# A two-block transformer layer on one core: the first projections from operands split in two, and modulation sums on two engines, summed as rows

### What is the reference?

```python
cond = jax.nn.silu(c)                            # c: (1, 1024)
mod = cond @ w_ada[l] + b_ada[l]                 # w_ada: 1024 x 6144, once for each block
shift1, scale1, gate1, shift2, scale2, gate2 = ...split(mod, 6)
hmix = _rmsnorm(x, norm_mix_w[l]) * (1.0 + scale1) + shift1
proj = hmix @ w_in[l]                            # 1024 x 3600
cb, cc, cx, nq, nk, nv, gqkv, gz, ga, gb = jnp.split(proj, split_at, axis=-1)
y_conv = cb * _dwconv(cc * cx, conv_a_w[l])
y_na = _neighbourhood_attention(nq, nk, nv, na_rpb[l])
y_gdn = _gdn_mixer(gqkv, gz, ga, gb, ...)
...
```

### What was edited?

- In the projections the tokens and the weights are split: ScalarE rounds a piece of weights (up to 128x512 elements) to float32r, VectorE makes the remainder, and TensorE makes three products (high by high, high by low, low by high) in place of one float32 product. Three slots hold the pieces. The tokens are scaled and split once, at the head of `stage_proj1`. Items with tokens on the partitions take a piece for all four token tiles before the next.
- Two of the first eight chunks and two of every five later ones are summed by GpSimd: one product of the whole chunk with the condition, then three additions that halve it. GpSimd also issues the later loads, in the same order of work.
- Each later chunk is summed over the partitions by one product with the ones stationary, which gives a row of 256; ScalarE copies it and sends it to the columns of `mod_raw` by two small DMAs.
- The chunks' slots and sums lie in `extra`, `OG` and `YT`, the raw tokens in `G`.

```diff
+    def mod_on_pool(self, j):
+
+        return j in (1, 4) if j < MGROUP else j % 5 in (1, 3)
+
...
         if j >= MSLOTS:
-            eng.wait_ge(self.m_acc, j - MSLOTS + 1)
+            eng.wait_ge(*self.mod_accumulated(j - MSLOTS))
...
+    def mod_accumulate_halving(self, pool, j):
+
+        link = self.pool_link.on(pool)
+        w, acc = self.mod_slots[j % MSLOTS], self.macc[:, j % MACC, :]
+        at = R_C + KD * (j // MCHUNKS)
+        pool.wait_ge(*self.mod_arrived(j))
+        link(pool.tensor_tensor(w, w, self.cols1[:, at:at + KD].unsqueeze(2).to_broadcast([P, KD, MCOLS]), ALU.mult))
+        link(pool.tensor_tensor(w[:, 0:4, :], w[:, 0:4, :], w[:, 4:8, :], ALU.add))
+        link(pool.tensor_tensor(w[:, 0:2, :], w[:, 0:2, :], w[:, 2:4, :], ALU.add))
+        if j >= MACC:
+            pool.wait_ge(self.m_turned, j - MACC + 1)
+        pool.tensor_tensor(acc, w[:, 0, :], w[:, 1, :], ALU.add).then_inc(self.mod_accumulated(j)[0], 1)
+
...
-        col = (j % MGROUP) * (MCOLS // P) + c
-        mm = pe.matmul(self.psum[:, 6 + g % 2, col:col + 1], self.macc[:, j % MACC, c * P:(c + 1) * P],
-                       self.cst(C_ONES, 1), start=True, stop=True)
-        if c == MCOLS // P - 1:
...
+    def mod_sum(self, pe, j):
+
+        pe.wait_ge(*self.mod_accumulated(j))
+        if j < MGROUP + 2:
+            pe.wait_ge(self.m_kept, 1)
+        else:
+            pe.wait_ge(self.m_row, j - MGROUP - 1)
+        pe.matmul(self.psum[0:1, 6 + j % 2, 0:MCOLS], self.cst(C_ONES, 1), self.macc[:, j % MACC, :],
+                  start=True, stop=True).then_inc(self.m_turned, 1)
+
+    def mod_row(self, act, rows, raw, j):
+
+        row, at = rows[0:1, j % 2, :], (j - MGROUP) * (MCOLS // P)
+        act.wait_ge(self.m_turned, j + 1)
+        if j >= MGROUP + 2:
+            act.wait_ge(self.m_landed[j % 2], MOD_LANDS * ((j - MGROUP) // 2))
+        act.activation(row, self.psum[0:1, 6 + j % 2, 0:MCOLS], ACT.Copy).then_inc(self.m_row, 1)
+        act.wait_ge(self.m_row, j - MGROUP + 1)
+        for m in range(MCOLS // P):
+            act.dma_start(raw[:, at + m:at + m + 1], row[:, m * P:(m + 1) * P],
+                          allow_slow_non_contiguous=True).then_inc(self.m_landed[j % 2], 16)
+
...
-                    dve.wait_ge(raw_kept, KD)
-                    for k in range(0, KD, 2):
-                        dve.tensor_scalar(self.HT[:, k, :], self.HT[:, k, :], scale[:, k:k + 1], shift[:, k:k + 1],
-                                          ALU.mult, ALU.add)
-
...
-        BANKS = 6
+        BANKS, CSLOTS, AHEAD_C = 6, 3, 2
+        by_tokens = {"nv": (2, 256), "gz": (1, COLS), "gab": (KD, 16)}
+        pieces, piece_at = [], {}
+        for n, (_, what, c, _) in enumerate(items):
+            rows = by_tokens[what][0] if what in by_tokens else 4
+            if what in by_tokens and c:
+                piece_at[n] = piece_at[n - 1]
+                continue
+            piece_at[n] = len(pieces)
+            pieces += [(n, k) for k in range(0, KD, rows)]
+        last_piece = {items[n][0]: x for x, (n, _) in enumerate(pieces)}
         with ExitStack() as ctx:
-            CB = self.sb(ctx, "CB", [P, 2, SEQ])
-            CC = self.sb(ctx, "CC", [P, 2, SEQ])
+            scratch = lambda at: B.YT[:, at:at + 2, :]
...
+            WH, WL = (self.sb(ctx, f"proj1_w_{n}", [P, CSLOTS, COLS], F32R) for n in ("hi", "lo"))
...
+            base = W.begin([(w_ready, last_piece[ld] + 1) for ld in range(len(widths))])
...
+            def piece_used(x):
+                n = pieces[x][0]
+                if x + 1 == len(pieces) or pieces[x + 1][0] != n:
+                    return summed, n + (TT if items[n][1] in by_tokens else 1)
+                return w_used, sum(pieces[j][0] == pieces[j + 1][0] for j in range(x + 1))
 
...
                 @block.gpsimd
                 def _(pool):
-                    for j in range(MGROUP, 2 * MCHUNKS):
-                        self.mod_load(pool, j)
+                    for j in range(MGROUP, 2 * MCHUNKS + MSLOTS):
+                        if j - MSLOTS >= MGROUP and self.mod_on_pool(j - MSLOTS):
+                            self.mod_accumulate_halving(pool, j - MSLOTS)
+                        if j < 2 * MCHUNKS:
+                            self.mod_load(pool, j)
 
                 @block.tensor
                 def _(pe):
-                    for n, (ld, what, c, _) in enumerate(items):
-                        turns = [(j, cc) for j in chunks_of(n - MOD_LAG) for cc in range(MCOLS // P)]
-                        if n == 0 or items[n - 1][0] != ld:
-                            W.wait(pe, base + ld)
+                    def dense(n):
+                        x = piece_at[n]
                         if n >= BANKS:
                             pe.wait_ge(copied, n - BANKS + 1)
-                        width = widths[ld]
-                        slot = W.slot(base + ld)[:, 0:KD * width].rearrange("p (k c) -> p k c", k=KD)
-                        bank = self.psum[:, n % BANKS, :]
-                        for k in range(KD):
-                            if turns and k:
-                                self.mod_turn(pe, *turns.pop(0))
-                            if what in ("nv", "gz", "gab"):
-                                cols = slice(256, 512) if what == "nv" else slice(0, width)
-                                wk = slot[:, k, cols]
-                                mm = pe.matmul(bank[:, 0:wk.shape[1]], self.HT[:, k, c * P:(c + 1) * P], wk,
-                                               start=(k == 0), stop=(k == KD - 1))
-                            else:
-                                mm = pe.matmul(bank, slot[:, k, c * P:(c + 1) * P], self.HT[:, k, :],
-                                               start=(k == 0), stop=(k == KD - 1))
+                        for h in range(2):
+                            pe.wait_ge(w_ready, x + h + 1)
+                            w = parts(x + h)
+                            for k in range(4):
+                                if n == 0:
+                                    pe.wait_ge(ready, 4 * h + k + 1)
+                                mm = matmul3(pe, self.psum[:, n % BANKS, :], [a[:, k, :] for a in w],
+                                             [a[:, 4 * h + k, :] for a in HTS], h + k == 0, h == 1 and k == 3)
+                            if h == 0:
+                                mm.then_inc(w_used, 1)
                         mm.then_inc(summed, 1)
+
+                    def dense_tokens(n):
+                        nk, wide = by_tokens[items[n][1]]
+                        pe.wait_ge(copied, n + TT - BANKS)
+                        for k0 in range(0, KD, nk):
+                            x = piece_at[n] + k0 // nk
+                            pe.wait_ge(w_ready, x + 1)
+                            w = parts(x)
+                            for t in range(TT):
+                                for k in range(nk):
+                                    mm = matmul3(pe, self.psum[:, (n + t) % BANKS, 0:wide],
+                                                 [h[:, k0 + k, t * P:(t + 1) * P] for h in HTS],
+                                                 [a[:, k, :] for a in w], k0 + k == 0, k0 + k == KD - 1)
+                                if k0 + nk == KD:
+                                    mm.then_inc(summed, 1)
+                            if k0 + nk < KD:
+                                mm.then_inc(w_used, 1)
+
+                    for n, (_, what, c, _) in enumerate(items):
+                        if what not in by_tokens:
+                            dense(n)
+                        elif c == 0:
+                            dense_tokens(n)
+                        for j in chunks_of(n - MOD_LAG):
+                            self.mod_sum(pe, j)
 
                 @block.scalar
...
+                    def rounds(x):
+                        if x < len(pieces):
+                            n = pieces[x][0]
+                            if x == 0 or items[pieces[x - 1][0]][0] != items[n][0]:
+                                W.wait(act, base + items[n][0])
+                            if x >= CSLOTS:
+                                act.wait_ge(*piece_used(x - CSLOTS))
+                            act.activation(parts(x)[0], source(x), ACT.Copy).then_inc(w_rounded, 1)
+
                     def silu(m):
 
                         if m >= 2:
                             act.wait_ge(conved, m + 1)
                             act.activation(B.G[:, m - 2, :], CV[:, m % 2, :], ACT.Silu).then_inc(silued, 1)
+
+                    rounds(0)
+                    for k in range(KD):
+                        act.wait_ge(scaled, k + 1)
+                        act.activation(HTS[0][:, k, :], RAW[:, k, :], ACT.Copy).then_inc(rounded, 1)
+                        if k in (1, 3):
+                            rounds(1 + k // 2)
...
+                        for j in chunks_of(n - MOD_LAG):
```

(152 more changed lines are left out.)

9 lines of the change are left out of this document (2 added, 7 removed).

### Where does the old version spend its time?

How to read it: one execution, slowest core, us unless ns; L and a number is a source line. 1 busy time by engine, 2 the same in 40 slices (tenths; PEclk the granted TensorE clock), 3 DMA queues, 4 the chain that set the end, 5 groups by cost and what they waited for, 6 DMA issues and landing times. The chain is left out here.

```text
span 2218.5 us, 22991 instructions
## 1 busy us (share of the span) xinstructions
PE 1877.2 (85%) x9028; PEld 1224.8 (55%) x9028; DVE 925.7 (42%) x1988; ACT 562.4 (25%) x1044; POOL 138.1 (6%) x177
## 2 busy tenths in 40 slices
PE   3999978798776888788788629999999969999895
PEld 2464524498454444444444328766764448888684
DVE  6789634624432111111111172244444566666335
ACT  3011133512111111111111152345862023332220
POOL 0111002312000000000000000000000000000000
PEclk9999969879877989889898858999999989999898
DMA  8787422000248999999999532312121143423210
GB/s 292 243 303 265 134 35 62 1 1 6 93 146 313 388 406 402 405 388 393 393 391 398 202 132 92 105 47 74 41 76 39 57 114 85 106 79 111 95 57 38
DMA packets 135367, 388.81 MB, mean 175 GB/s; under 512 B 20291, under 2 KB 74013, under 8 KB 122077
## 3 DMA queue, kind: packets, MB, share of 16 engines
q1 hardware_dynamic: 110669, 260.20, 33.1%
q10 hardware_dynamic: 9760, 71.83, 8.3%
q0 software_dynamic: 14832, 55.32, 7.4%
HBM read 370.80 MB, written 16.52 MB: 175 GB/s over the span
## 5 line engine op out<-in xcount | busy, mean ns | idle before, releaser
L513 PE MATMUL psum<-HT,ring 128*128 128x512 f32 x352 | 165.7, 613 | 3.9 <-PEq L390 3.9
L201 PE MATMUL psum<-HT_hi,up_w_hi 128*128 128x512 f32 x352 | 138.7, 394 | 8.1 <-DVE up_w_lo L193 8.1
L1942 PE MATMUL psum<-ring,ex_XT 128*64 128x256 f32 x1152 | 137.2, 395 | 5.1 <-DMA ring<-in_expert_w 3.7
L203 PE MATMUL psum<-HT_hi,up_w_lo 128*128 128x512 f32 x352 | 140.9, 400 | 0.0
L202 PE MATMUL psum<-HT_lo,up_w_hi 128*128 128x512 f32 x352 | 139.2, 395 | 0.0
L1954 PE MATMUL psum<-expert_weights,ex_hiddenT 128*64 128x512 f32 x256 | 86.7, 839 | 47.0 <-DMA expert_weights<-in_expert_w 47.0
L1954 PE MATMUL psum<-extra,ex_hiddenT 128*64 128x512 f32 x288 | 88.0, 766 | 43.2 <-DMA extra<-in_expert_w 43.2
L1942 PE MATMUL psum<-expert_weights,ex_XT 128*64 128x256 f32 x1024 | 119.5, 389 | 0.9 <-ACT ex_XT L1997 0.9
L2036 DVE TENSOR_TENSOR ex_hidden<-ex_silu,psum 128x256 f32<-128x256 f32 x34 | 14.3, 422 | 247.3 <-PE psum L1942 239.8
L351 DVE SCALAR_TENSOR_TENSOR mod_acc<-mod_weights,cols,mod_acc 128x256 f32<-128x256 f32 x224 | 108.6, 485 | 8.0
L1942 PEld LDWEIGHTS psum<-ring,ex_XT 128*64 128x64 f32 x1152 | 81.4, 136 | 54.7 <-issue 5.7
(11 more groups left out here) (441 smaller groups left out, 3383.3 us busy)
## 6 DMA issues: line engine op xcount, KB each, us to landing
ring<-in_expert_w SPq DMA_DIRECT2D x36, 2048.0 KB, 18.2
expert_weights<-in_expert_w SPq DMA_DIRECT2D x33, 2048.0 KB, 18.3
ring<-in_w_in SPq DMA_DIRECT2D x17, 2048.0 KB, 10.8
extra<-in_expert_w ACTq DMA_DIRECT2D x15, 2048.0 KB, 25.1
expert_weights<-in_expert_w ACTq DMA_DIRECT2D x15, 2048.0 KB, 25.1
mod_weights<-in_w_ada POOLq DMA_DIRECT2D x26, 1024.0 KB, 5.9
ring<-in_w_up SPq DMA_DIRECT2D x44, 512.0 KB, 6.4
OG<-in_w_ada POOLq DMA_DIRECT2D x14, 1024.0 KB, 5.8
```

Source lines behind the costliest of these rows:

```text
L201: pe.matmul(out, left[0], right[0], start=start, stop=False)
L203: return pe.matmul(out, left[1], right[0], start=False, stop=stop)
L513: mm = pe.matmul(bank, slot[:, k, c * P:(c + 1) * P], self.HT[:, k, :], start=(k == 0), stop=(k == KD - 1))
L1942: mm = pe.matmul(bank[g * BLK:(g + 1) * BLK, :].rearrange("q (p f) -> q p f", f=2), XT[:, k, :], up_w[weight_set(n)][m][:, k, :] .rearrang ...
```

### What were the times without the change?

| | before |
|---|---|
| time, median of 3 runs | 2210.52 us (2203.73 to 2217.79) |
| time of the profiled execution | 2220.38 us |
| its span | 2218.5 us |
| PE busy | 1877.2 us (85%) |
| DVE busy | 925.7 us (42%) |
| ACT busy | 562.4 us (25%) |
| POOL busy | 138.1 us (6%) |
| DVE busy, 100 to 150, 150 to 200, 200 to 250 us | 43.94, 44.79, 47.14 us |
| PE granted clock in each of these stretches | 1.00 |
| convolution of an item on DVE (L569, L570, L571, mean) | 501, 751, 752 ns |
| `mod_weights` loads, issue to landing (median of 26) | 5.9 us |

### What happened to the run time?

Change in run time: +5.1%.

| | before | after |
|---|---|---|
| time, median | 2207.12 us (4 runs, 2201.38 to 2217.79) | 2333.74 us (4 runs, 2317.14 to 2335.18) |
| ratio to before | 1 | 1.0509, 95% interval 1.0467 to 1.0551 |
| last `GAB` copy, the end of the projections | 275.7 us | 389.9 us |
| VectorE busy, from 50 us to that end | 179.70 us (375 operations) | 273.78 us (319 operations) |
| TensorE busy in the same stretch, granted clock | 223.29 us, 0.97 | 236.26 us, 0.78 |

The account below looks back on a forecast made before the run. The prediction took TensorE to bound the projections, VectorE close behind. Coupled, the stage would take 190 to 200 us in place of 212; with the first item's 5 us less 3, net 15 to 20 us gained: 2193 us, range 2163 to 2224.

Parts of the forecast that it names:

- TensorE bounds the stage before: In the projections, TensorE streams without a gap from about 50 to 262 us; VectorE is busy 136 of 150 us.
- The price of a pass: In the projections, a single pass costs 0.234 us, so three cost 0.70 us, 0.16 less than the product before.
- TensorE alone would give back 36 us: In the projections, 33 us from 176 + 32 wide products and about 3 from the 32 half-wide ones.
- the products of 16 columns: Token products in the projections, 32 of them; the saving was counted only over wide and half-wide products.
- VectorE's sum: In the projections: 24 chunks 90 us, 57 weight remainders 39, tokens 10, convolutions 31; 170 us, all in order.
- GpSimd's 7.6 us a chunk: GpSimd's time to sum one chunk in the projections, from 3840 elements at 1039 ns per 512.
- its order of loads: GpSimd issues all loads in work order; with 5.9 us of landing and three slots, five chunks take some 23.5 us, eight times 188.
- The coupled stage: The projections with TensorE, VectorE and GpSimd waiting on each other: 190 to 200 us in place of 212.
- the 2 us net at its head: The first item waits for token scaling and splitting, about 5 us, less 3 for scaling that leaves the stage before.
- The way named for a slower kernel: Late chunk loads hold VectorE, that holds weights' remainders; five chunks take 29 us, stage 232 us, kernel 2232 us; slower 0.12.

### Why was the prediction wrong?

The main cause is that VectorE stands still while GpSimd adds or multiplies. VectorE's 319 operations of the projections took 273.8 us in the changed kernel and 166.0 us when GpSimd's sums of its 16 late chunks were left out. The stage was 92 us shorter then, out of the 114 us that the change had added to it. With additions on GpSimd that nothing needs, beside a VectorE that did all the late sums itself, the kernel took 2334.9 us (one run), and without those additions 2249.0 us. When GpSimd filled tiles with zeros for as long instead, VectorE's two-input operations kept their lengths (751 ns a convolution step, 2711 beside the sums), and the stage was 72 us shorter than with the sums.

- That TensorE bounds the stage before, with VectorE close behind, held: TensorE was busy 223.3 of 226 us, VectorE 179.7.
- The price of a pass held: passes (single float32r products) of 512 columns start 0.23 us apart in the full-clock stretches, so three are 0.70 us against 0.86. What was off was that TensorE alone would give back 36 us: from 223.3 us busy it would have come to 187, and even without GpSimd's sums it was busy 213.8 us, at a granted clock of 0.89 (0.97 before). After a wait of 13.65 us the passes started 0.43 us apart, at the 1.2 GHz level, for 12 passes, so a wait cost some 2.3 us beyond its own length. The prediction also counted no difference for the products of 16 columns. There a single pass costs as much as one of the two instructions of the float32 product, 0.11 us at full clock and 0.21 at half, so three passes cost half as much again. With the late sums on VectorE the 96 passes took some 20 us, all at half clock, where the 64 instructions before had taken some 10, a third of them at full clock.
- The step that failed is VectorE's sum, 170 us of operations in strict order, with GpSimd's chunks beside them at no cost to VectorE. As a sum of operations that run alone it was right within 4 us (166.0). But it priced them beside an idle GpSimd, and the same plan put GpSimd to work for 139 us. It took 60 us off VectorE (16 chunks of 3.74 us) and left out the 107.8 us that they cost: a chunk kept GpSimd busy 8.7 us and held VectorE for 6.7 of them. The share would have had to cost under 3.74 us of standstill a chunk to be worth anything.
- GpSimd's 7.6 us a chunk was a little low (its own terms give 7.8, and 8.7 us were measured), and its order of loads was not the limit: VectorE waited 5.9 us in all for chunks to land.
- The coupled stage was forecast 12 to 22 us shorter than before; less the 2 us net at its head that is 10 to 20, not the 15 to 20 that the forecast used. This failed even without the standstill: with GpSimd's sums left out it took 248 us from 50 us on, against 226 us before. TensorE waited there 12.4 us for remainders, 4.2 us for the tokens' and 13.9 us for ScalarE's copies of the row sums. Which of these waits makes up the 22 us was not tested.
- The way named for a slower kernel was late loads, with 29 us for five chunks. Five chunks took about 42 us (340 / 8), from standstill and not from loads, so the bound of the range was too low by the same missing term. The range ended at 2224 us, below the 2232 us of this very case.
- With all late chunks on VectorE the kernel took 2249.0 us, 1.8% above before (0.9 to 2.7%). The split moved 57 remainders (36.9 us) and the tokens' onto the engine next to the limit; VectorE was then busy 47.4 and 47.6 us in two stretches of 50 where TensorE was busy 37.7 and 43.0, and TensorE waited 26.2 us for remainders in all: in these stretches VectorE was the fuller engine.

The Trainium skill has the mechanism in the page "SBUF — State Buffer", section "Who interferes with whom": VectorE and GpSimd share a pair of ports to the SBUF, an instruction of VectorE with two inputs in the SBUF contends with one of GpSimd that reads there, and the one that comes second waits for the whole of the other. By that rule a remainder or a convolution step that meets a multiplication of 3.62 us takes up to that much longer. The trace agrees in the main: one of 0.75 us took 4.94, which is 4.19 longer, and the 0.6 us above the multiplication stays open. On which of the two waits it does not agree, by the recorded starts: VectorE's operation was first (206.59 against 207.36) and still waited. The same section says that such an instruction does not contend with one of GpSimd that only writes, while VectorE's two-port modes, which `TENSOR_SCALAR` can enter, do. Beside fills, two-input operations kept 751 ns and `TENSOR_SCALAR` grew from 501 to 1341 ns, which agrees with both halves. The Trainium skill's page "Perfetto Trace Analysis", section "Optimizing Scalar/DVE Operations", says of moving work between these two engines that it "might not help"; here it cost 3.3% of the time before (ratios of 1.0509 with GpSimd's late sums and 1.0182 without).

### What carries over to other kernels?

Where the engines behave as here, work moved from VectorE to GpSimd is worth the VectorE time it saves less the time that VectorE's two-input operations stand still while GpSimd reads; in this kernel 8.7 us on GpSimd took 6.7 us from VectorE to save 3.7. Look for it in the profile as one operation whose mean has grown while its minimum has not, and put the timelines of the two engines side by side. A cheaper product for TensorE whose operands another engine must prepare is first a load on that engine: price it there, and expect the clock to fall where TensorE then waits (0.97 in this stage before, 0.78 after).

### What was not expected of the hardware?

- Additions whose results nobody reads (116.3 us of them) lengthened a kernel by 86 us, although no other engine waited for them and VectorE waited 0.0 us for the loads issued behind them.
- GpSimd's multiplication of 128x2048 by a column took 3.62 us, but its addition of 128x1024 took 2.34 to 2.75 us, more for a column.
- A single pass of 16 columns starts 0.11 us after the one before at a granted clock of 1.00, and 0.21 us at 0.50. Each of the two instructions of the float32 product of 16 columns took the same at either clock (in the kernel before 0.11 us from 264.9 us on at 1.00, some 0.21 us from 270 us on at 0.50). So three passes (0.34 or 0.64 us) are dearer than the float32 product (0.22 or 0.42 us), while at 512 columns they are cheaper.
- The clock also fell without any wait of TensorE: with all late sums on VectorE and packed into the first 22 items, it was 1.00 from 318.3 to 321.4 us and 0.50 from 321.6 to 335 us, while passes of 16 columns ran without a gap:

```profile
318.33 0.26 PE L204 MATMUL psum<-proj_w_hi,HT_lo 128*128 128x16 f32 x1
318.44 0.26 PE L202 MATMUL psum<-proj_w_hi,HT_hi 128*128 128x16 f32 x1
...
325.24 0.36 PE L202 MATMUL psum<-proj_w_hi,HT_hi 128*128 128x16 f32 x1
325.45 0.36 PE L203 MATMUL psum<-proj_w_lo,HT_hi 128*128 128x16 f32 x1
```

- By the recorded starts the held operation came first (VectorE's at 206.59, GpSimd's at 207.36), and yet it ended after GpSimd's. Which of two operations was let through is read from the ends, not from the recorded starts.
